# Gates and dilated attention interleaved on TensorE, masks multiplied on VectorE, expert weights in eight neighbouring rows per partition

### Which function is being tuned?

```python
def reference(x, ...):                       # x: (8, 4096, 1024) float32, one sequence per core
    h = rms_norm(x, norm1_g)
    proj = h @ w_in                          # 1024 x 5888
    qa, ka, va, qn, kn, vn, ga, gn = split(proj)    # 768 x3, 512 x3, 1024 x2 columns
    # 12 dilated heads of 64, in three groups of 4: (window, dilation) = (128,1), (512,4), (2048,16)
    qa, ka = rotary(rms_norm(qa)), rotary(rms_norm(ka))
    for each group: o_g, lse_g = windowed softmax attention: keys within 64 steps of the query,
                                 along every dilation-th token
    y_a = sum_g softmax_g(lse_g) * o_g       # merged by the softmax denominators
    y_b = neighbourhood_attention(rms_norm(qn), rms_norm(kn), vn, na_rpb)   # 8 heads, 64-wide grid
    x = x + (sigmoid(ga) * (y_a @ P_A) + sigmoid(gn) * (y_b @ P_B)) @ w_out
    h2 = rms_norm(x, norm2_g)
    aff = softmax(h2 @ w_router); gates, idx = top_k(aff.T, 512)            # 16 experts choose 512 tokens each
    x = x + scatter_add(idx, gates * ((silu(xin @ w_gate) * (xin @ w_up)) @ w_down))
    return x
```

### Which lines change?

The gates are no longer projected ahead of stage C. One list, `order`, interleaves the 128 gate items with the 80 score items (s) and 80 value items (p) of the first five pairs; 23 of 80 steps get a second gate item, and the last step of the first four pairs gets eight. The sixth pair runs alone behind them. Gate items now use two PSUM banks, and the scores of the first five pairs one buffer (two banks) in place of two. The q and k of the first five pairs use one SBUF buffer; the sixth pair has the other, which lies over the projection's weights. ScalarE computes tanh(x/2) in place of the sigmoid, and VectorE makes 0.5 t + 0.5 of it into one of four staging buffers. The mask is now 0 or 1 and is multiplied into the exponentials by VectorE; the mask matmuls are gone. ScalarE's Ln and Exp of the denominators work in place, and ysum has one buffer in place of two. The neighbourhood values are loaded back (Vn) behind the last gate item. Gate and up weights of an expert are laid out so that partition p holds rows 8p to 8p+7 (h2 is stored with its columns permuted to match), and their conversion moves two rows (8 KB of float32) per piece. Several SBUF and PSUM places are exchanged; the table of constants is loaded after the gates.

```diff
     q2 = np.arange(512)[None, :] % 256
-    b[:, B_DMASK:B_DMASK + 512] = (((q2 >= pk) & (q2 - pk <= 128)) - 1.0) * 30000.0
+    b[:, B_DMASK:B_DMASK + 512] = (q2 >= pk) & (q2 - pk <= 128)
     c[:, C_IOTA:C_IOTA + 129] = np.arange(129)[None, :]
     c[:, C_CAP:C_CAP + 32] = 256.0
     rs = np.ones(512, np.float32)
...
@@ -223,12 +224,18 @@
 
             src = (wg_d, wu_d, wg_d, wu_d, wd_d, wd_d)[j]
             hf = (0, 0, 1, 1, 0, 1)[j]
-            return src[x].rearrange("(c p) f -> p c f", p=128)[:, 4 * hf:4 * hf + 4, :]
+            rows = "(p c) f -> p c f" if j < 4 else "(c p) f -> p c f"
+            return src[x].rearrange(rows, p=128)[:, 4 * hf:4 * hf + 4, :]
 
         def convert(e, k):
 
             n, m, c = k // 24, k % 24 // 8, k % 8
-            e.dma_start(out=wcv_d[n, m, :, c, :], in_=(wg_d, wu_d, wd_d)[m][PRE[n], c * 128:(c + 1) * 128, :]).then_inc(cv_st, 16)
+            src = (wg_d, wu_d, wd_d)[m][PRE[n], c * 128:(c + 1) * 128, :]
+            if m < 2:
+                dst = wcv_d[n, m].rearrange("p c f -> (p c) f")[c * 128:(c + 1) * 128, :]
+                e.dma_start(out=dst.rearrange("(a b) f -> a (b f)", b=2), in_=src.rearrange("(a b) f -> a (b f)", b=2)).then_inc(cv_st, 16)
+            else:
+                e.dma_start(out=wcv_d[n, m, :, c, :], in_=src).then_inc(cv_st, 16)
...
                 convert(e, k)
 
 
-        NSTG, NVST = 7, 8
+        NSTG, NVST, NSTG_G = 7, 8, 4
         hT = at("hT", M_HT, [128, 8, S], BF16)
-        Vg = [at("Vg%d" % g, (M_V0, M_V1, M_V2)[g], [128, 32, 256], BF16) for g in range(3)]
+        Vg = [at("Vg%d" % g, (M_V0, M_V1)[g], [128, 32, 256], BF16) for g in range(2)]
+        V16 = at("V16", M_V2, [128, 2, 32, 128], BF16)
         cosT = at("cosT", M_X, [128, S], F32)
         sinT = at("sinT", M_X + 16 * K, [128, S], F32)
-        Vn = at("Vn", M_X, [128, 32, 512], BF16)
+        Vn = at("Vn", M_HT, [128, 32, 512], BF16)
         wbf = ring_at("wbf", M_W, 2, [128, 8, 2 * CW], BF16)
...
-                npair[n] = c_pair
+                k = (c_g - 1) // 2 % NSTG_G if kd == 'g' else c_pair % NSTG
+                nslot[n] = k
                 if b % 2 == 0:
-                    c_st[c_pair % NSTG] += 1
-                nst[n] = c_st[c_pair % NSTG]
-                if b % 2 == 1:
+                    c_st[k] += 1
+                nst[n] = c_st[k]
+                if b % 2 == 1 and kd != 'g':
                     c_pair += 1
...
         def B_mm_pe(e, i):
 
             n, ci, kd, j, tb = itemsB[i]
             if n == first_of[ci]:
                 e.wait_ge(w_ld[ci // 2 % 2], w_landed[ci])
-            if n >= 4:
+            g_ = n - GS
+            if g_ >= 2:
+                e.wait_ge(b_th, g_ - 1)
+            elif n >= 4:
                 psA_free(e, n - 4)
-            ps = psA[n % 4]
+            ps = psA[n % 4] if g_ < 0 else psA[g_ % 2]
             wb_ = wchunk(ci)
             if kd == 'v':
                 tok = v_tokens(n)
@@ -516,7 +536,6 @@
                 if s == 26:
                     e.dma_start(out=cosT[:], in_=cos_d).then_inc(cs_ld, 16)
                     e.dma_start(out=sinT[:], in_=sin_d).then_inc(cs_ld, 16)
...
         def B_sp(e):
-            for i in range(NB1, NB + 3):
-                if i < NB:
-                    n, ci, kd, j, tb = itemsB[i]
-                    nm, col0, off = chunks[ci]
-                    if n >= VN0 and kd == 'v' and j % 4 == 3:
...
                         B_store(e, n, qkT_d, QK_ROW[nm] + off + j * 128, tb)
-                if NB1 <= i - 3 < NB:
+                if NB1 <= i - 3:
                     n, ci, kd, j, tb = itemsB[i - 3]
                     nm, col0, off = chunks[ci]
                     if kd == 'd' and tb % 2 == 1:
                         e.wait_ge(b_add, nd[n])
                         B_store(e, n, qkT_d, QK_ROW[nm] + off + j * 128, tb)
+                if i == VN0:
+                    e.wait_ge(b_nrm, NQ)
+                    e.wait_ge(b_add, ND)
+                    for k in range(NSTG):
+                        e.wait_ge(stg_st[k], 16 * qd_st[k])
+                    C_load_pair(e, 0)
 
...
-        yAT = at("yAT", M_HT + 32 * K, [128, 2, S], BF16)
-        ysum = ring_at("ysum", M_HT + 48 * K, 2, [128, 512], F32)
-        dsum = ring_at("dsum", M_HT + 52 * K, 2, [128, 512], F32)
-        lnd = at("lndC", M_HT + 56 * K, [128, 512], F32)
-        rdC = ring_at("rdC", M_HT + 58 * K, 2, [128, 512], F32)
+        yacc = at("yacc", M_X, [128, S], F32)
+        dacc = at("dacc", M_X + 16 * K, [128, S], F32)
+        yAT = at("yAT", M_V2, [128, 2, S], BF16)
         qD = [at("qD0", M_S, [128, S], BF16), at("qD1", M_W, [128, S], BF16)]
         kD = [at("kD0", M_S + 8 * K, [128, S], BF16), at("kD1", M_W + 8 * K, [128, S], BF16)]
         pt = ring_at("pt", M_S + 16 * K, 3, [128, 2, 512], BF16)
+        dsum = ring_at("dsum", M_S + 30 * K, 2, [128, 512], F32)
+        ysum = at("ysum", M_S + 34 * K, [128, 512], F32)
+        th = ring_at("th", M_S + 36 * K, 2, [128, 512], F32)
         esC = ExitStack()
+        sps = pring(esC, "sps", 2, [128, 2, 512], F32)
         yo = pring(esC, "yo", 2, [128, 512], F32)
         do = pring(esC, "do", 2, [128, 512], F32)
-        sps = pring(esC, "sps", 2, [128, 2, 512], F32)
...
         c_y = sem("c_y")
         c_d = sem("c_d")
@@ -813,94 +822,146 @@
         closing = [w for w in range(NWIN) if pairs[w // 8][0] == 0]
         z_of = {w: z for z, w in enumerate(closing)}
 
+        NF = end_c[4]
+
+
+        order = []
+
+        def steps_of_pair(pi, gs):
+
+            first, last = end_c[pi] - 16, end_c[pi] - 1
+            for i in range(first, last + 1):
+                order.append(('s', i))
+                mine = gs[i - first]
+                order.extend(('g', n) for n in mine[:1])
+                if i - 2 >= first:
+                    order.append(('p', i - 2))
+                if i < last:
+                    order.extend(('g', n) for n in mine[1:])
+                else:
+                    order.extend(('g', n) for n in mine[1:3])
+                    order.append(('p', last - 1))
+                    order.extend(('g', n) for n in mine[3:5])
+                    order.append(('p', last))
+                    order.extend(('g', n) for n in mine[5:])
+
+        todo = list(range(GS, NB))
+        n_c = 0
+        for pi in range(5):
+            gs = []
+            for k in range(16):
+                n_c += 1
+                if k == 15 and pi < 4:
+                    m_ = 8
+                else:
+                    m_ = 2 if n_c * 23 % 80 < 23 else 1
+                gs.append(todo[:m_])
+                del todo[:m_]
+            steps_of_pair(pi, gs)
+        assert not todo, len(todo)
+        for i in range(NF, NC_):
+            order.append(('s', i))
+            if i > NF:
+                order.append(('p', i - 1))
+        order.append(('p', NC_ - 1))
+
         def C_load_pair(e, pi):
             g, hp = pairs[pi]
-            k_ = pi % 2
+            k_ = pi // 5
             row = (4 * g + 2 * hp) * 64
-            if pi >= 2:
-                e.wait_ge(c_s, end_c[pi - 2])
+            if 1 <= pi < 5:
+                e.wait_ge(c_s, end_c[pi - 1])
             e.dma_start(out=qD[k_][:], in_=qkT_d[row:row + 128, :]).then_inc(qd_ld[k_], 16)
             e.dma_start(out=kD[k_][:], in_=qkT_d[768 + row:768 + row + 128, :]).then_inc(qd_ld[k_], 16)
 
-        def C_begin_loads(e):
-
-            vn_stored(e)
-            for k in range(NSTG):
-                e.wait_ge(stg_st[k], 16 * qk_st[k])
-            C_load_pair(e, 0)
-
-        def C_sp(e):
-            e.wait_ge(b_mm, NB)
-            C_load_pair(e, 1)
+        def BC_sp(e):
+            for (kind, i) in order:
+                if kind == 'g':
+                    n, ci, kd, j, tb = itemsB[i]
+                    nm, col0, off = chunks[ci]
+                    if tb % 2 == 1:
+                        e.wait_ge(b_sig, ng[n])
+                        B_store(e, n, sgT_d, SG_ROW[nm] + off + j * 128, tb)
+                    if n == NB - 1:
+                        e.wait_ge(b_mm, NB)
+                        C_load_pair(e, 5)
+                        D_load_pair(e, 0)
+                        vn_stored(e)
+                        for m in range(4):
+                            for a in range(8):
+                                e.dma_start(out=Vn[a * 16:(a + 1) * 16, :, :].rearrange("j (i m) c -> j m i c", m=4)[:, m],
+                                            in_=vn_d.rearrange("(i a m j) c -> a m j i c", a=8, m=4, j=16)[a, m]).then_inc(vn_ld, 16)
+                if kind == 's' and i + 1 in end_c.values() and i + 1 < NF:
+                    C_load_pair(e, (i + 1) // 16)
             B_stored(e)
-            C_load_pair(e, 2)
-            for m in range(4):
-                for a in range(8):
-                    e.dma_start(out=Vn[a * 16:(a + 1) * 16, :, :].rearrange("j (i m) c -> j m i c", m=4)[:, m],
```

(308 more changed lines are left out.)

165 lines of the change are left out of this document (71 added, 94 removed).

### What does the profiler show before the change?

One profiled execution on the slowest core, in us unless ns is written; L12 is line 12 of the kernel. 1 busy time (PEld: TensorE's weight loads), 2 busy tenths in 40 slices (PEclk: granted clock), 3 DMA queues, 4 the chain that ended last, 5 costly groups with the idle time before them and its releaser, 6 DMA issues.

```text
span 2222.3 us, 43715 instructions; the slowest of 8 cores (2194.5 to 2222.3 us)
## 1 busy us (share of the span) xinstructions
PE 2021.1 (91%) x15059; PEld 1112.7 (50%) x15059; DVE 925.8 (42%) x1524; ACT 987.1 (44%) x1692; POOL 595.9 (27%) x706
## 2 busy tenths in 40 slices
PE   5999997998799998988889999549999999999997
PEld 4964443466344445554456666334444444444443
DVE  4558994441000025454467776553232223222210
ACT  5557776861223346676634444312222222222232
POOL 4336662111111110111133332203223231323221
PEclk9999998999999999999999999659999999999999
DMA  9659999999999996768766775746669979799994
GB/s 247 190 82 131 145 142 151 149 155 138 168 156 163 165 196 162 178 93 173 147 120 213 248 245 173 208 96 189 190 185 180 291 137 244 189 211 198 241 163 66
DMA packets 168228, 384.33 MB, mean 173 GB/s; under 512 B 14928, under 2 KB 58192, under 8 KB 157520
## 3 DMA queue, kind: packets, MB, share of 16 engines
q0 software_dynamic: 85856, 170.56, 52.4%
q1 hardware_dynamic: 69776, 198.40, 31.4%
q10 hardware_dynamic: 12384, 12.58, 1.8%
HBM read 401.03 MB, written 163.58 MB: 254 GB/s over the span
## 4 chain that ended last, share of the span: by engine, by line
PE 74%; DVE 7%; issue 5%; ACT 4%; SPq 4%; DMA 3%; POOL 1%; another core or an unknown queue 1%; DVEq 0%; ACTq 0%; POOLq 0%
PE ps_psA L495 15%; PE ps_psG L1753 10%; PE ps_psG L1759 10%; PE ps_psG L1775 10%; PE ps_psX L1349 5%; PE ps_psA L491 4%; SPq L393 4%; PE ps_psE L1366 2%; PE ps_sps L874 2%; DMA sgT<-sb_stg 2%; PE ps_sps L879 2%; PE ps_spn L1125 2%; PE ps_psE L1364 1%; DMA sb_wbf<-w_in 1%; PE ps_tpF L1337 1%
## 5 line engine op out<-in xcount | busy, mean ns | idle before, releaser
L495 PE MATMUL ps_psA<-sb_hT,sb_wbf 128*128 128x512 bf16 x2304 | 528.2, 381 | 28.6 <-ACT sb_stg L608 15.4
L495 PEld LDWEIGHTS ps_psA<-sb_hT,sb_wbf 128*128 128x128 bf16 x2304 | 225.9, 98 | 295.7 <-issue 36.3
L1852 DVE TENSOR_TENSOR sb_actT<-sb_sa,ps_psG 128x512 bf16<-128x512 f32 x128 | 88.0, 688 | 476.4 <-PE ps_psG L1759 449.7
L1753 PE MATMUL ps_psG<-sb_xinT,sb_wgu 128*128 128x512 bf16 x1024 | 243.5, 381 | 1.0 <-DVE sb_xinT L1824 1.0
L1759 PE MATMUL ps_psG<-sb_xinT,sb_wgu 128*128 128x512 bf16 x1024 | 242.2, 379 | 0.0
L1775 PE MATMUL ps_psG<-sb_wdn,sb_actT 128*128 128x512 bf16 x1024 | 223.6, 379 | 1.2 <-DVE sb_actT L1852 1.2
L1799 ACT ACTIVATE sb_sa<-ps_psG 128x512 f32<-128x512 f32 x128 | 76.4, 597 | 319.4 <-PE ps_psG L1753 319.4
L1687 POOL DMA_INDIRECT out<-sb_yst,sb_idx_all x64 | 101.8, 1591 | 288.7 <-ACT sb_yst L1815 263.3
L491 PE MATMUL ps_psA<-sb_wbf,sb_hT 128*128 128x256 bf16 x1280 | 149.2, 277 | 17.5 <-DMA sb_wbf<-w_in 13.5
L1759 PEld LDWEIGHTS ps_psG<-sb_xinT,sb_wgu 128*128 128x128 bf16 x1024 | 100.4, 98 | 121.3 <-issue 0.8
L1753 PEld LDWEIGHTS ps_psG<-sb_xinT,sb_wgu 128*128 128x128 bf16 x1024 | 99.3, 98 | 119.6 <-issue 3.0
(11 more groups left out here) (164 smaller groups left out, 3094.4 us busy)
## 6 DMA issues: line engine op xcount, KB each, us to landing
sb_wgu<-wcv SPq DMA_DIRECT2D x40, 1024.0 KB
sb_xt<-x SPq DMA_DIRECT2D x64, 512.0 KB, 6.1
wcv<-w_gate POOLq DMA_DIRECT2D x80, 256.0 KB, 14.2
qkT<-sb_stg SPq DMA_DIRECT2D x80, 256.0 KB, 15.0
wcv<-w_up POOLq DMA_DIRECT2D x80, 256.0 KB, 13.8
wcv<-w_down POOLq DMA_DIRECT2D x80, 256.0 KB, 16.4
sb_wdn<-wcv SPq DMA_DIRECT2D x20, 1024.0 KB
sgT<-sb_stg SPq DMA_DIRECT2D x64, 256.0 KB, 14.9
```

The costliest lines, as they stand in the source:

```text
L495: ins = e.matmul(ps[:], lhsT=wb_[:, c, j * 128:(j + 1) * 128], rhs=hT[:, c, tb * 512:(tb + 1) * 512], start=(c == 0), stop=(c == 7))
L1753: ins = e.matmul(pa[:], lhsT=wgu[2 * k_][:, c, fsl], rhs=xT[:, c, :], start=(c == 0), stop=(c == 7))
```

### How long did it take before?

| | |
|---|---|
| median of 3 runs | 2233.84 us (2226.07 to 2317.06) |
| the profiled execution | 2224.22 us, span of its slowest core 2222.3 us |
| busy over the span | PE 91%, ScalarE 44%, VectorE 42%, GpSimd 27% |
| chain that ended last | PE 74%, DVE 7%, issue 5%, ACT 4% |
| gates | 549 to 786 us of the span |
| dilated attention | 786 to 958 us |
| Exp of the dilated scores | 96, 929 ns each |
| sigmoids | 128, 597 ns each; ScalarE idle before them 118.4 us for matmuls, 43.7 us for stores of gates |
| VectorE per window of group 0 | two additions (1039 and 1030 ns), one product (686 ns) |

### Faster or slower?

Slower: a run takes 1.2% more time than it did.

The changed kernel against the kernel before: ratio 1.0118, 95% interval 1.0081 to 1.0154. The profiled execution took 2261.28 us, its slowest core 2259.4 us (2224.22 and 2222.3 us before). The medians of these five runs each (2327.29 and 2317.06 us) can't be compared, since both hold runs in which one half or both halves of the chip were clocked lower; the ratio leaves those out.

The account below looks back on a forecast made before the run. PE was taken to bound gates and dilated attention, VectorE the sixth pair: 224 + 92 + 40 + 10 + 8 us make 374 us, 35 less than before. Forecast 2198 us, range 2165 to 2233 us.

Parts of the forecast that it names:

- changes of pair, stores and late values: Gates and dilated attention: one-buffer pair changes, waits for stores and the late load of neighbourhood values add about 8 us.
- the exposed load: Before the sixth pair: its q and k load only after the last gate, exposing about 10 us, the time to landing.
- What PE has to do: Gates and dilated attention: 128 gate items 224 us, 80 interleaved items 92 us, sixth pair 40 us.
- VectorE has room there: Inside the mix of gates and dilated items, VectorE has room, as a step lasts about 4 us on PE.
- the 1.15 us of a dilated item: Interleaved dilated items: PE takes 1.05 us without masks, estimated at 1.15 over the groups; 80 items make 92 us.
- The time that was to be beaten: Gates and dilated attention before the change: 549 to 958 us, 409 us.
- The strongest way to slower: Gates' stage, DMA share 1.01 to 1.07: stores and single-buffered loads stall PE 45 and 40 us, about 2283 us.
- The sixth pair: Dilated attention, last pair alone: VectorE decides, 2.5 us per item of mask and half a window, 40 us for 16.
- The mask's price: Dilated attention: masks cost VectorE 1.1 us per item, scaled from 4415 ns for 4096 bf16 columns.
- The weights' half: Expert weights' conversion: wider pieces worth little, counted as nothing, since PE and not DMA ends the experts' stage.

### Why was the prediction wrong?

The prediction was 2198 us, 35 us faster; measured was a ratio of 1.0118, slower, with 2261 us in the profiled execution. The main cause, shown by the runs: in the interleaved stretch the q and k loads of the second to sixth pair compete with the weight conversions and the stores of gates for the DMA engines, and PE stops for whichever is late. Leaving those loads out took 41 us from the stretch (422.1 to 380.9 us on the median core), and the kernel was level with the one before (ratio 0.9990): so they account for the slowdown, and the gain that was forecast was missing even without them. Leaving the conversions out of the stretch instead, all loads kept, took 31 us from it (390.9 us).

The forecast for the stretch was 374 us. The 48 us up to 422.1 are, within 2 us, 23 more for the loads, 21 more for five mixed pairs and 2 more for the sixth.

- **The step that failed: changes of pair, stores and late values at 8 us, the exposed load at 10.** Together the loads cost 41 us. The changed kernel's PE waits 32.3 us for k in four places, 16.5 of them before the sixth pair (slowest core), and VectorE waits about 26 us for stores of gates (median core). These two stand for each other: with the loads kept but nothing waiting for them the stretch still took 413.9 us, because the stores waited instead (54 us of VectorE). Removing a wait freed only 8 of the 41 us; removing traffic freed 31 (conversions) or 41 (the loads, with their waits).
- **What PE has to do** was priced at 224 us for gates, 92 us for the dilated items of five pairs and 40 us for the sixth pair, 356 us with nothing late. With the late loads left out the five mixed pairs took 337 us instead of 316 and the sixth 42 (core 3). Of the 21 us, 13 are idle time of PE, which the forecast put at nothing inside the mix, on the ground that VectorE has room there: 10.4 us fall into the third pair, where PE waits for VectorE's sums and for ScalarE. The other 8 are a mis-sized price: a gate item takes 1.83 us in the chain of work of the changed kernel (start us, us, what), against 1.75 us where gates stand alone, which would be 10 us for 128 items; the 1.15 us of a dilated item was then about right.

```profile
674.40 1.83 PE ps_psA L515 x8
676.79 1.83 PE ps_psA L515 x8
```

- **The time that was to be beaten** was the slowest core's, 409 us from 549 to 958 us. The median core of the kernel before took 398.2 us from its last value item to the first neighbourhood score; the slowest had 15.4 us in which PE waited behind late stores of gates, the median core about 1 us. So 11 us of the forecast gain lay in the choice of the core, and the stretch without the late loads is 17 us shorter than before and not 53.
- **The strongest way to slower was named rightly and given too little weight.** The prediction said that full DMA queues, four staging buffers and one q and k buffer could stall PE for 45 and 40 us, at a chance of 0.07. The rows it rested on held signs of it: a DMA share of 1.01 to 1.07 in the gates' stage, and 43.7 us of ScalarE's waits for stores there with seven buffers. The times to landing were taken as fixed prices, 10.4 us for k; they are prices of a queue, 19.9 us with the conversions and 9.3 us without (core 3). The kernel before could bear 16.0 us on that core: it had two q and k buffers, each load had a whole pair to land in, and PE had no wait for a DMA there. It could mostly bear slower stores too: a store of gates landed in 15.2 us on that core, twice the 7.6 us of the changed kernel, and PE had no wait for ScalarE's staging buffers in the gates (0 to 7.7 us over seven cores, 15.4 us on the slowest). So the time to landing alone does not say what PE loses; the time that the buffers leave for it counts as well.
- The Trainium skill's page "DMA: Bandwidth & Descriptors", section "Queues, rings and completion order", says that each of the DMA engines goes round the queues that have work for it, packet by packet. The landing times of this case fit that, with 9.3 us for k when the conversions' queue was still and 19.9 us when it was not; no run here tells it from another way of sharing the engines.
- **A term that was left out.** The value items ended at 554.1 us instead of 541.4. The first pair's load was placed ahead of the stores of neighbourhood values in SyncE's queue; a run with it behind them ended the value items at 542.0 us (545.5 to 555.5 in the seven kernels with it ahead), but its first scores waited for their k and the stretch grew by 13.5 us. Neither order won anything, as that load was exposed in the one and held up the stores in the other.
- **The sixth pair** was put at 40 us, with masks at 1.1 us and VectorE as the limit. It took 42 us (first Exp at 946.8, first neighbourhood score at 988.6, slowest core), with masks at 631 ns, and with PE at a granted clock of 0.50 (1.2 GHz) for most of it. That the number came out near is luck: VectorE was busy for 26 of the 42 us and PE for 24, so neither was full. The same low clock, and 42 us, came without the stop for the load, so the clock is not a cost of the wait as such. What the cheaper mask gave and the lower clock took there was not measured apart.
- **The mask's price** came from a bf16 operation with a broadcast operand (4415 ns for 4096 columns, 1.1 ns a column); the mask took 631 ns for up to 1024. The Trainium skill's page "VectorE: DVE Perf Modes", section "What auto-detection actually checks", has an operation of two sources at double rate when every tensor is 16-bit with steps of one; the two rows agree, as the slow one repeats one element along its innermost dimension.
- **The weights' half** was counted as nothing and gave nothing: alone it had a ratio of 1.0017 (0.9981 to 1.0053), although a conversion landed in 9.7 us instead of 20.8 on core 3. PE ends the experts' stage, as read.
- **The exchange of ScalarE's tables** between Tanh and Ln was left out of the sum. In the changed kernel that shows no cost: with Ln replaced by a copy the stretch took 421.5 us in place of 422.1. With the late loads gone it stands where PE waits: in the third pair two table loads of 1.28 us each lie between the sum of a window and the Tanh that frees PE's bank, and the idle 10.4 us are there. How much of them is the tables' was not measured.

What stays open: why a gate item takes 1.83 us between dilated items; how the 10.4 us of the third pair divide between table loads and VectorE's sums; what sets the 42 us of the sixth pair; the 3 us more behind the stretch, up to the output projection; and whether the mix would pay with two q and k buffers and seven staging buffers, since no run gave it more than it has.

### What carries over to other kernels?

Interleaving two stages to fill an engine also shares out their buffers, and so shortens the time that each transfer may take to land: before trusting the sum of busy times, compare for each buffer the time it gives a transfer with the time to landing while the other queues are full. Here a store of gates took twice as long to land in the kernel before (15.2 against 7.6 us, core 3), and with seven staging buffers and four PSUM banks PE did not wait for one on that core. When one wait ends at a DMA and its removal is priced, ask which other transfer is behind it in the queue; here taking the wait away gave 8 us and taking traffic away 31 to 41. Pieces of twice the size made the conversions land in half the time on one core and the kernel no faster, since no conversion ended a stage; ask first what ends it.

### What did the runs show of the hardware that had not been expected?

- The same 1 MB load landed in 9.3, 16.0 and 19.9 us (medians, core 3) with the conversions absent, in the kernel before and in the changed one. A 256 KB store of gates took 2.5, 15.2 and 7.6 us in the same three, and in the run with unread loads one store took 31.6 us beside a q and a k load issued 3 us ahead of it.
- A store can be held up by a transfer that nobody waits for: VectorE's waits for stores of gates went from 11 us without the later loads to 54 us with loads into unread SBUF (median core), and to 73.2 us with copies within DRAM (core 3).
- In the sixth pair, running alone, PE was granted 0.50 to 0.66 while it was busy for some 5.7 of every 10 us, with the 17 us stop ahead of it and without. In the kernel before the last pair had the full clock, PE being busy for 20.64 of 28 us (930 to 958 us, core 6).
- 18 table loads of 1283 ns on ScalarE, most of them between Tanh and Ln within one pair, cost nothing that the stretch of the changed kernel shows; with the late loads gone, such loads stand between a window's sum and the Tanh that PE waits for.
- Eight matmuls of 128x512 took 1.83 us between dilated items and 1.75 us in a row.
